# A three-part change to a two-block transformer kernel: router without scatters, rotary stage inside the projection, softmax division on GpSimd

## The edit

1. The norm stage and the router become one stage. The tables and router weights load from its start, with two semaphores. The logits are made transposed, by eight matmuls with the weights stationary and 512 columns moving, then transposed back. The counting matmuls are merged to six. The table of slots is made on chip: each token's slot is split into a place within its block and a block number, both become one-hot masks on VectorE, the second multiplied by the token's number, and sixteen matmuls add their products in PSUM. The scatters, the zeroing and the read-back go.
2. The stage that normalised and rotated the axial heads becomes a side task of the projection's linear stage (`AxialNorm`), whose column chunks run in the order 2, 3, 0, 1. The bias tables load at the end of that stage, without a wait; the heads stage waits for them, and VectorE adds the mask there. The sink, mask and gain loads move to the projection.
3. In attention all 64 divisions move to GpSimd.

```diff
-def router_stage(nc, g, I, h2T, slot_tok, r):
...
+def router_stage(nc, g, I, r, xrows, gain, shift):
...
+            sp.dma_start(wr[:, :, :], I["w_router"][0].rearrange("(p k) n -> p k n", k=KD)).then_inc(s["ldw"], 16)
+            for dst, src in ((br[:, :], I["b_router"].rearrange("o n -> n o")), (strict[:, :], I["t_strict"]), (iota[:, :], I["t_iota"]),
+                             (iotap[:, :], I["t_iotap"]), (tokid[:, :], I["t_tokid"])):
+                sp.dma_start(dst, src).then_inc(s["ldc"], 16)
             for t in range(NT):
-                for k in range(TOPK):
-                    nc.gpsimd.indirect_dma_start(slot_tok, bass.IndirectOffsetOnAxis(ap=r.slot[:, t, k:k + 1], axis=0),
-                                                 tokid[:, t:t + 1], None).then_inc(s["put"], 16)
+                sp.wait_ge(s["xn"], t + 1)
+                sp.dma_start(rows[:, t, :], xn[:, t, :]).then_inc(s["st"], 16)
+            sp.wait_ge(s["st"], 16 * NT)
...
         @blk.tensor
         def _(pe):
...
             for t in range(NT):
+                pe.wait_ge(s["xn"], t + 1)
                 for k in range(KD):
-                    last = nc.tensor.matmul(g.PS[:, 0, t * NE:(t + 1) * NE], h2T[:, k, t * P:(t + 1) * P], wr[:, k, :], start=k == 0, stop=k == KD - 1)
+                    last = nc.tensor.transpose(g.PS[:, k, t * P:(t + 1) * P], xn[:, t, k::KD], g.ident[:, :])
+                    if t == NT - 1:
+                        last.then_inc(s["tr"], 1)
+            pe.wait_ge(s["ldw"], 16)
+            for k in range(KD):
+                pe.wait_ge(s["hd"] if k % 2 else s["ha"], k // 2 + 1)
+                last = nc.tensor.matmul(g.PS[0:NE, 0, :], wr[:, k, :], h2T[:, k, :], start=k == 0, stop=k == KD - 1)
...
+            pe.wait_ge(s["lgT"], 1)
+            for t in range(NT):
+                last = nc.tensor.transpose(g.PS[:, 1, t * NE:(t + 1) * NE], lgT[:, t * P:(t + 1) * P], g.ident[0:NE, 0:NE])
...
             pe.wait_ge(s["mask"], 1)
-            for t in range(NT + 1):
-                for q in range(min(t, NT - 1) + 1):
-                    nc_lhs = strict if q == t else g.ones
-                    last = nc.tensor.matmul(g.PS[:, 1, t * NE:(t + 1) * NE], nc_lhs[:, :], mask[:, q, :], start=q == 0, stop=q == min(t, NT - 1))
+            nc.tensor.matmul(g.PS[:, 2, 0:NE], strict[:, :], mask[:, 0, :], start=True, stop=True)
+            for q in range(NT):
+                last = nc.tensor.matmul(g.PS[:, 2, (q + 1) * NE:(NT + 1) * NE], g.ones[:, :], mask[:, q:q + 1, :].to_broadcast([P, NT - q, NE]),
+                                        start=q == 0, stop=q == NT - 1)
+                if q == 0:
+                    nc.tensor.matmul(g.PS[:, 2, NE:NT * NE], strict[:, :], mask[:, 1:NT, :], start=False, stop=False)
             last.then_inc(s["pos"], 1)
...
+            for t in range(NT):
+                pe.wait_ge(s["obt"], t + 1)
+                pe.wait_ge(s["op"], t + 1)
+                for k in range(TOPK):
+                    last = nc.tensor.matmul(g.PS[:, 3, 0:NBLK], op[:, t, k, :], ob[:, t, k, :], start=t == 0 and k == 0, stop=t == NT - 1 and k == TOPK - 1)
+            last.then_inc(s["tab"], 1)
...
         @blk.scalar
         def _(act):
+            for k in range(0, KD, 2):
+                act.wait_ge(s["tr"], k + 1)
+                nc.scalar.activation(h2T[:, k, :], g.PS[:, k, :], ACT.Identity, scale=gain[:, k:k + 1], bias=shift[:, k:k + 1]).then_inc(s["ha"], 1)
+            act.wait_ge(s["mm"], 1)
+            act.wait_ge(s["ldc"], 16 * 5)
+            nc.scalar.activation(lgT[:, :], g.PS[0:NE, 0, :], ACT.Identity, bias=br[:, 0:1]).then_inc(s["lgT"], 1)
...
+            nc.vector.reciprocal(rs[:, :], g.root[:, :]).then_inc(s["rs"], 1)
+            dve.wait_ge(s["rs"], 1)
+            for t in range(NT):
+                nc.vector.tensor_scalar(xn[:, t, :], g.x[:, t, :], rs[:, t:t + 1], None, ALU.mult).then_inc(s["xn"], 1)
+            for k in range(1, KD, 2):
+                dve.wait_ge(s["tr"], k + 1)
+                nc.vector.tensor_scalar(h2T[:, k, :], g.PS[:, k, :], gain[:, k:k + 1], shift[:, k:k + 1], ALU.mult, ALU.add).then_inc(s["hd"], 1)
...
+            dve.wait_ge(s["idf"], 1)
+            for t in range(NT):
+                nc.vector.tensor_tensor(oh[:, t], iota[:, None, 0:NE].to_broadcast([P, TOPK, NE]),
+                                        idf[:, t, 0:TOPK, None].to_broadcast([P, TOPK, NE]), ALU.is_equal).then_inc(s["oh"], 1)
+            dve.wait_ge(s["oh"], NT)
+            nc.vector.reduce_sum(mask[:, :, :], oh[:, :, :, :].rearrange("p t k e -> p t e k"), AX.X).then_inc(s["mask"], 1)
...
-            dve.wait_ge(s["idf"], 1)
...
+            dve.wait_ge(s["slu"], 1)
+            nc.vector.tensor_scalar(pbi[:, 0], r.slot[:, :, :], P - 1, None, ALU.bitwise_and).then_inc(s["int"], 1)
+            nc.vector.tensor_scalar(pbi[:, 1], r.slot[:, :, :], 7, None, ALU.logical_shift_right).then_inc(s["int"], 1)
+            dve.wait_ge(s["int"], 2)
+            nc.vector.tensor_copy(pbf[:, :, :, :], pbi[:, :, :, :]).then_inc(s["pf"], 1)
+            dve.wait_ge(s["pf"], 1)
+            for t in range(NT):
+                nc.vector.tensor_tensor(ob[:, t], iota[:, None, 0:NBLK].to_broadcast([P, TOPK, NBLK]),
+                                        pbf[:, 1, t, :, None].to_broadcast([P, TOPK, NBLK]), ALU.is_equal).then_inc(s["ob"], 1)
+            for t in range(NT):
+                dve.wait_ge(s["ob"], t + 1)
+                nc.vector.tensor_scalar(ob[:, t], ob[:, t], tokf[:, t:t + 1], None, ALU.mult).then_inc(s["obt"], 1)
+                nc.vector.tensor_tensor(op[:, t], iota[:, None, :].to_broadcast([P, TOPK, P]),
+                                        pbf[:, 0, t, :, None].to_broadcast([P, TOPK, P]), ALU.is_equal).then_inc(s["op"], 1)
...
-            dve.wait_ge(s["tab"], 16)
-            nc.vector.tensor_copy(tabf[:, :], tab[:, :]).then_inc(s["tf"], 1)
-            dve.wait_ge(s["trt"], 1)
+            nc.vector.tensor_scalar(r.meta[0:1, 0:P], g.PS[0:1, 4, 0:P], float(NE - 1), None, ALU.min)
+            dve.wait_ge(s["tab"], 1)
             nc.vector.tensor_copy(r.idx[:, :], g.PS[:, 3, 0:NBLK])
...
-        with ExitStack() as c2:
-            h2T = c2.enter_context(nc.sbuf_tensor("h2T", [P, KD, SEQ], F32))
-            norm_stage(nc, g, "nm", g.x, NT, gain, shift, h2T, rows_out=scratch.xrows, known=True)
-            router_stage(nc, g, I, h2T, scratch.slot_tok, r)
+        router_stage(nc, g, I, r, scratch.xrows, gain, shift)
...
-def axial_stage(nc, g, name, pj, gq, gk, I, vv, rep_dram, sw_dram, gg_cols):
...
+class AxialNorm(Side):
+
+
+    sems = ["xsq", "xss", "xrt", "xrc", "xn", "xgn", "xr", "xo"]
+    FIRST = 10
     NH = AX_H + KV_H
+
+    def __init__(self, nc, g, pj, vv):
+        self.nc, self.g, self.vv = nc, g, vv
+        self.x = pj[:, :, AX_OFF:AX_OFF + self.NH * HD].rearrange("p t (h d) -> p t h d", d=HD)
+
+    def tiles(self, st):
+        NH = self.NH
+        self.s = st.s
+        self.sq = st.sb("xsq", [P, 2, NH, HD])
+        self.ss = st.sb("xss", [P, NT, NH])
+        self.rt = st.sb("xrt", [P, NT, NH])
+        self.rc = st.sb("xrc", [P, NT, NH])
+        self.gg = st.sb("xgg", [P, 2, HD])
+        self.cs = st.sb("xcs", [P, NT, 2, 2, HD // 4])
+        self.tmp = st.sb("xtmp", [P, 4, NH, 2, HD // 4])
+
+    def pool(self, pool):
+        for v in (self.vv.hi, self.vv.lo):
+            self.nc.gpsimd.memset(v[:, :, :].bitcast(F32), 0.0)
+
+    def act(self, act, p):
+        nc, s = self.nc, self.s
+        if p == self.FIRST:
+            act.wait_ge(s["act"], NT)
+            act.wait_ge(s["dve"], NT)
+            for t in range(NT):
+                if t >= 2:
+                    act.wait_ge(s["xss"], t - 1)
+                nc.scalar.activation(self.sq[:, t % 2], self.x[:, t], ACT.Square).then_inc(s["xsq"], 1)
+        if p == self.FIRST + 1:
+            act.wait_ge(s["xss"], NT)
+            nc.scalar.activation(self.rt[:, :, :], self.ss[:, :, :], ACT.Sqrt, bias=self.g.eps[:, 0:1], scale=1.0 / HD).then_inc(s["xrt"], 1)
+
+    def dve(self, dve, p):
+        nc, s = self.nc, self.s
+        if p == self.FIRST:
+            for t in range(NT):
+                dve.wait_ge(s["xsq"], t + 1)
+                nc.vector.reduce_sum(self.ss[:, t, :], self.sq[:, t % 2], AX.X).then_inc(s["xss"], 1)
+        if p == self.FIRST + 1:
+            dve.wait_ge(s["xrt"], 1)
+            nc.vector.reciprocal(self.rc[:, :, :], self.rt[:, :, :]).then_inc(s["xrc"], 1)
+            dve.wait_ge(s["xrc"], 1)
+        if self.FIRST < p <= self.FIRST + NT:
+            self.tile(dve, p - self.FIRST - 1)
+
+    def tile(self, dve, t):
+        nc, s, x, tmp, gg, NH = self.nc, self.s, self.x, self.tmp, self.gg, self.NH
+        nc.vector.tensor_tensor(x[:, t], x[:, t], self.rc[:, t, :, None].to_broadcast([P, NH, HD]), ALU.mult).then_inc(s["xn"], 1)
+        dve.wait_ge(s["xn"], t + 1)
```

(143 more changed lines are left out.)

108 lines of the change are left out of this document (6 added, 102 removed).

## The computation

```python
def moe_ffn(h, w_router, b_router, ...):          # 32 experts, the best 4 of each token
    logits = h @ w_router + b_router
    top_val, top_idx = lax.top_k(logits, TOP_K)
    top_w = jax.nn.softmax(top_val, axis=-1)
    ...                                           # each expert's tokens padded to blocks of 128
    dest = pad_start[e_sorted] + jnp.arange(N * TOP_K) - grp_start[e_sorted]
    slot_tok = jnp.full((n_slots,), N).at[dest].set(flat_tok[order])
    ...                                           # block by block: gather rows by slot_tok, run the expert

def second_block(...):                            # in each of 2 layers
    proj = (rms_norm(x, g_attn[l]) * (1 + sc_a) + sh_a) @ w_in[l]     # 1024 -> 2048
    qa, ka, va, qb, kb, vb, qc, kc, vc = split_cols(proj, IN_SPLITS)
    ya = neighborhood_attention(qa, ka, va, rpb_na[l])                # 4 heads
    yb = sliding_window_attention(qb, kb, vb, sink_sw[l], t5_table)   # 6 heads, 2 key heads
    yc = axial_attention(qc, kc, vc, gq_ax[l], gk_ax[l])              # 6 heads, 2 key heads
    ...

def axial_attention(q, k, v, gq, gk):
    q = apply_axial_rope(rms_norm(q, gq), cos, sin)
    k = apply_axial_rope(rms_norm(k, gk), cos, sin)
    ...                                           # softmax(q k^T / 8) v
```

## The kernel as it stood

| what | before |
|---|---|
| median of 3 runs (lowest, highest) | 4142.16 us (4141.14, 4148.45) |
| the profiled execution's own time | 4153.59 us |
| its span | 4151.8 us |
| mean granted TensorE clock | 0.926 of full speed |
| busy share of the span | PE 88%, PE weight loads 74%, DVE 66%, ACT 48%, POOL 8% |
| router, from the norm stage's first instruction to the index table | 1203.17 to 1272.86 us |
| first layer: last projection copy, first head copy, first score | 2718.92, 2749.08, 2773.05 us |

### One profiled run, no edit

One profiled execution on the slowest core, in us unless ns is written; L12 is line 12 of the kernel. 1 busy time (PEld: TensorE's weight loads), 2 busy tenths in 40 slices (PEclk: granted clock), 3 DMA queues, 4 the chain that ended last, 5 costly groups with the idle time before them and its releaser, 6 DMA issues. The chain is left out here.

```text
span 4151.8 us, 50573 instructions
## 1 busy us (share of the span) xinstructions
PE 3650.8 (88%) x18633; PEld 3077.7 (74%) x18633; DVE 2748.2 (66%) x3226; ACT 1992.6 (48%) x2607; POOL 329.9 (8%) x339
## 2 busy tenths in 40 slices
PE   4999999899974999999999993858799987778998
PEld 2779999868763888888888883746588765667876
DVE  4776666637345999999999996567555234854333
ACT  4533323223124888888888883248322221753222
POOL 0021111100001000000000001020000001100000
PEclk8989999999976999999999997879899998899999
DMA  4342000037226999999999994610356322012321
GB/s 159 104 163 81 1 0 0 16 141 259 102 94 226 365 379 381 383 386 380 380 379 379 379 379 170 213 32 31 104 170 191 103 82 52 31 41 71 102 89 69
DMA packets 264716, 733.57 MB, mean 177 GB/s; under 512 B 35918, under 2 KB 141038, under 8 KB 212086
## 3 DMA queue, kind: packets, MB, share of 16 engines
q1 hardware_dynamic: 250984, 681.45, 45.2%
q0 software_dynamic: 8704, 32.52, 2.3%
q10 hardware_dynamic: 4896, 17.83, 1.1%
HBM read 684.44 MB, written 52.80 MB: 178 GB/s over the span
## 5 line engine op out<-in xcount | busy, mean ns | idle before, releaser
L1977 DVE TENSOR_TENSOR ex_WP_lo<-ex_W,ex_WP_hi 128x2048 fp32r<-128x2048 f32 x408 | 919.2, 2287 | 45.0 <-ACT ex_WP_hi L1902 40.2
L1902 ACT CAST ex_WP_hi<-ex_W 128x2048 fp32r<-128x2048 f32 x408 | 766.3, 1910 | 181.3 <-PE PS L73 180.5
L71 PE MATMUL PS<-ex_WP_hi,ex_xT_hi 128*128 128x512 f32 x1088 | 428.9, 394 | 16.7 <-DVE ex_WP_lo L1977 8.4
L73 PE MATMUL PS<-ex_WP_hi,ex_xT_lo 128*128 128x512 f32 x1088 | 425.9, 391 | 0.0
L72 PE MATMUL PS<-ex_WP_lo,ex_xT_hi 128*128 128x512 f32 x1088 | 425.8, 391 | 0.0
L71 PE MATMUL PS<-lhT_hi,fu_WP_hi 128*128 128x512 f32 x704 | 281.2, 399 | 23.0 <-DVE fu_WP_lo L2639 23.0
L72 PE MATMUL PS<-lhT_lo,fu_WP_hi 128*128 128x512 f32 x704 | 279.0, 396 | 0.0
L73 PE MATMUL PS<-lhT_hi,fu_WP_lo 128*128 128x512 f32 x704 | 278.4, 395 | 0.0
L71 PEld LDWEIGHTS PS<-ex_WP_hi,ex_xT_hi 128*128 128x128 f32 x1088 | 205.7, 189 | 62.3 <-issue 17.4
L73 PEld LDWEIGHTS PS<-ex_WP_hi,ex_xT_lo 128*128 128x128 f32 x1088 | 205.5, 189 | 43.4
L72 PEld LDWEIGHTS PS<-ex_WP_lo,ex_xT_hi 128*128 128x128 f32 x1088 | 205.7, 189 | 40.8
(11 more groups left out here) (548 smaller groups left out, 8289.1 us busy)
## 6 DMA issues: line engine op xcount, KB each, us to landing
ex_W<-in_w_gate SPq DMA_DIRECT2D x136, 1024.0 KB, 7.3
ex_W<-in_w_up SPq DMA_DIRECT2D x136, 1024.0 KB, 7.7
ex_W<-in_w_down SPq DMA_DIRECT2D x136, 1024.0 KB, 8.1
ringb<-in_w_gu SPq DMA_DIRECT2D x88, 512.0 KB, 4.1
ringb<-in_w_mod SPq DMA_DIRECT2D x72, 512.0 KB, 5.2
ringa<-in_w_mod SPq DMA_DIRECT2D x56, 512.0 KB, 5.4
s_ybuf<-x_sb SPq DMA_DIRECT2D x1, 24576.0 KB, 64.8
ringb<-in_w_down SPq DMA_DIRECT2D x44, 512.0 KB, 3.5
```

The costliest lines, as they stand in the source:

```text
L71: nc.tensor.matmul(out, lhs.hi, rhs.hi, start=start, stop=False)
L73: return nc.tensor.matmul(out, lhs.lo, rhs.hi, start=False, stop=stop)
L1902: nc.scalar.copy(WP.hi[:, c % RP], W[:, c % RAW]).then_inc(s["hi"], 1)
L1977: nc.vector.tensor_tensor(WP.lo[:, c % RP], W[:, c % RAW], WP.hi[:, c % RP].bitcast(F32), ALU.subtract).then_inc(s["lo"][c % RP], 1)
```

## On the chip

The kernel now needs 2.5% less time.

The kernel after takes 4042.57 us (median of 4, 4036.69 to 4046.66) against 4145.31 us before (4141.14 to 4149.29): a ratio of 0.9751, 95% interval [0.9732, 0.9771]. The medians are 102.7 us apart.

The account below looks back on a forecast made before the run. It took three places to bound the kernel: TensorE waiting in the router and between projection and heads, and attention with no engine full. 31 + 46 + 14 = 91 us, 4142 to 4051 us, expected between 4022 and 4090.

Parts of the forecast that it names:

- 31 in the router: Router stage: overlapped tables and matmuls, fewer counting matmuls and a table made on chip save about 31 us.
- 46 around the gap: Between projection and heads: rotation leaves, less the mask addition's cost, plus the earlier sink load; about 46 us in two layers.
- 14 from the division: Attention: VectorE and ScalarE each lose half of the division; 7 us a layer, 14 together.
- The rotation leaves the gap: Between projection and heads: of TensorE's 30 us a layer, 25 go and an estimated 5 stay.
- the projection hides the rotation: Projection: TensorE was expected to set the pace and hide the VectorE work; no size of its own.
- The mask addition on VectorE in the heads: Heads stage: 4 x 896 columns of mask addition, moved to VectorE, cost about 4 us there.
- sink load out of the way: The earlier sink load gives about 2 us back against the mask addition's cost.
- The one-hot table: Router, from slots to index table: masks, conversions and last matmuls take 8 instead of 25.3 us, 17 less.
- the counting with the softmax moved back: Router: fewer counting matmuls and the softmax moved back give an estimated 5 us.
- the logits: Router: tables load beside the norm and eight wide matmuls overlap the evacuations, an estimated 9 us less.
- GpSimd's pass: Attention: GpSimd's division of 512 columns needs between 0.61 and 1.25 us, under the 1.8 us step of a tile.
- The slow side that was named: Attention: at 2.6 us each GpSimd's pass becomes the step, losing 102 us against 77 gained, about 4167 us; slower 0.03.

## Review

### Why the prediction was right, and which terms were off

The main cause of the measured gain (102.7 us between the medians, 107.1 between the two profiled executions) is TensorE's wait between the projection and the heads of the second block: 30.9 and 29.9 us before, 2.1 and 2.1 after, 56.6 us in two layers. The router gives 34.2 us and attention 22.6; the heads stage gives 5.4 back. The prediction had 91 us from the same three places (31 in the router, 46 around the gap, 14 from the division), and the time fell within its range, 8 us below its likeliest value. The gains lay where it put them; by stage the three were 34.2, 57 and 16.5 us. What it missed is the second chain in the gap, and the sizes that follow.

- **The rotation leaves the gap (25 us a layer predicted).** Measured are 28.8 and 27.8 us: of the gap 2.1 us are left, not the 5 estimated for barrier, last copies and a GpSimd copy. That the projection hides the rotation held: from first to last matmul it takes 104.9 and 104.5 us in the first layer before and after, 91.4 and 91.0 in the second. The mask addition on VectorE in the heads was put at 4 us a layer; its four instructions take 4.4 us and TensorE's wait for the first score grows by 4.5, but the stage by only 2.9 and 2.5 us. In the first layer the head transposes take 13.8 us instead of 15.5: before, they began at a granted clock of 0.5 of full speed (1.2 GHz) after the idle gap, 0.84 on average; now they run at 1.00 (2.4 GHz). With the sink load out of the way (1 us a layer predicted; attention reaches its first reciprocal 2.8 us earlier), the net is about 57 us, where 46 were predicted. This is the largest miss.
- **What filled the gap.** The prediction named the rotation alone and gave the bias tables, loaded in the same stage, no term. That the change moved both is what made its sum come out; in this its reasoning was incomplete and its result in part luck. Two chains, the rotation and the loading of the tables, ran side by side. With the rotation put back into a stage of its own, and the tables still early, TensorE waits 22.7 us a layer and the kernel takes 4080.65 us, 38.1 more than after. With the tables loaded and waited for behind the projection, and the rotation still hidden, it waits 19.1 us and the kernel takes 4072.47 us, 29.9 more. So either chain alone, with the mask addition already on VectorE, keeps over 19 of 31 us. The rest of the old gap was a collision: with GpSimd's mask additions left out of the kernel before, the wait fell to 22.6 and 22.5 us, by 8.3 and 7.4, and the kernel by 12.0 us (4133.39 us). That wait, with both chains in the gap, is as long as the rotation's alone: by these runs the tables lay wholly beside it, and taking out only them would have gained nothing beyond the end of the collision. In that stage VectorE's products with both operands in SBUF took 0.28 us alone and 2.15 us beside GpSimd's additions of about 2.1 us each. The Trainium skill, SBUF — State Buffer, section "Who interferes with whom", says that a VectorE instruction with two SBUF inputs contends with a GpSimd instruction that reads SBUF, and calls the ports that they share an exclusive lock; the trace agrees, with 0.29 us becoming 2.15 us. In attention VectorE's evacuations with one operand in PSUM kept their length beside GpSimd's new multiplies (686 ns before, 683 after).
- **Router (31 us predicted).** 34.2 us in the traces, 33.2 us as the only change. The one-hot table was sized right (16.5 us gained, 17 predicted), as was the counting with the softmax moved back (4.7, predicted 5); the logits were not: 13.0 us gained, 9 predicted. There TensorE's wait of 7.5 us for the tables falls to 0.2, the matmuls take 7.0 us instead of 13.9, and the way back through bias and transposes costs 1.2.
- **Division (14 us predicted).** With the divisions given back to VectorE and ScalarE attention is 8.4 and 8.1 us longer, 16.5 in all, and the kernel takes 4056.14 us, 13.6 more; the term was about right. Its price was not: GpSimd's pass was put between 0.61 us, a copy's, and 1.25 us, scaled from a two-input addition; it takes 1.56 us for 512 columns. It stays nearly hidden because TensorE's transposes of a tile come 1.62 us apart where it is the limit, and the tiles behind the first 16 come 1.7 and 2.0 us apart on average. The slow side that was named, GpSimd's pass becoming the step, was thus nearer than said: in the first four tiles TensorE does wait for it, 1.6 us together, and in the next eight 0.06 us a tile are left. That it was not the step of the stage as a whole is shown by sending every second division back to VectorE: attention took 136.7 and 137.5 us, longer and not shorter than the 134.7 and 135.0 with all on GpSimd, and 27.0 us against 27.2 in the first 16 tiles.
- **Where the division paid.** Not evenly by 64 tiles: 1.0 us in the first 16 (neighbourhood heads), 2.3 in the next 24 (sliding window) and 5.1 in the last 24 (axial). An average busy share of 84% over the stage hid that TensorE already had tiles without a gap in the first 16.

Open: with the tables loaded and waited for behind the projection, the gaps grew by 34.0 us and the heads stages by 4.0, yet the profiled span by 24.6 and the median by 29.9. Most of the 13.4 us between the first two lie in stretches that the edit does not touch: from the first layer's attention to the second's projection, for one, 481.4 us passed at a granted clock of 0.95, against 487.2 at 0.93 in the kernel after. Executions of the kernel after alone lie 10 us apart (4036.69 to 4046.66), so times per layer are good to some us only; what sets the clock in such a stretch isn't shown. Nor was the collision looked for with the mask addition put back on GpSimd in the kernel after.

### What to carry to other kernels

A gap that several chains fill side by side is worth little until the last of them leaves it: time each chain alone (here 20.6 us above the final wait for the rotation, 17.0 for the tables), and don't take the name of a barrier's releaser for the work that was last. Where VectorE work on two SBUF operands runs beside GpSimd work, look for instructions that have grown: here leaving out four GpSimd additions a layer made the kernel 12.0 us faster, and on VectorE the same additions lengthened the heads stage by 5.4 us in both layers together. Before an operation moves to another engine, find a row of that very operation there; a copy's length or a scaled addition missed it by 25% and more.

### What the runs showed of the hardware that was not expected

- GpSimd's multiply by a column of scalars takes 1564, 1244 and 924 ns for 512, 384 and 256 columns, 2.5 ns a column and 0.28 us besides; a copy of 512 columns takes 612 ns on the same engine.
- Sixteen indirect scatters of 128 places each stood 1.27 us apart and with the read-back took 24.7 us (1247.32 to 1272.0); one-hot masks and 16 matmuls (32 passes in the trace, 7.03 us) made the same table in PSUM, and with its conversion 9.9 us passed.
- Beside GpSimd's multiplies of the kernel after, VectorE's evacuations with an operand in PSUM kept their length, as did its 128x1 reciprocal at 0.16 us. Of its instructions with two SBUF operands, 128x512 scalar_tensor_tensors took up to 0.98 us in each layer, against 0.74 to 0.75 alone, while a tensor_tensor of the same size kept 0.68 us. In the kernel before, 0.29 us had become 2.15 beside GpSimd's two-input additions.
